# Input slabs in a near and a far part: 736 of 1032 tokens ahead of the query weights, the rest behind the second key weights

## The chip, the cores and the metric

One Trainium2 chip, 8 cores, one launch. The metric is device microseconds of the slowest core. Engines: TensorE (PE, with its weight loads as PEld), VectorE (DVE), ScalarE (ACT), GpSimd (POOL) and SyncE (SP), which issues most DMAs.

## The reference

One decoder layer for a prompt of 1024 tokens and 8 samples of 8 tokens (D_MODEL 1024): RMSNorm, one combined input projection, differential attention (branch A), three dilated sliding-window groups (B), a gated merge, an output projection and a SwiGLU FFN. What this change touches is only the first step:

```python
def rmsnorm(x, g):
    xf = x.astype(jnp.float32)
    y = xf * lax.rsqrt(jnp.mean(xf * xf, axis=-1, keepdims=True) + RMS_EPS)
    return (y * g.astype(jnp.float32)).astype(x.dtype)
...
def project(h, w_in, pos):
    z = h @ w_in
...
qa, ka, va, qb, kb, vb, ga, gb = project(rmsnorm(xp, mix_pre_norm[l]), w_in[l], pos_p)
```

## The kernel before, in words

Each core owns 128 prompt tokens and one sample of 8 tokens, and computes keys and values of all 1024 prompt tokens for itself. Its input `xT` is transposed: 8 slabs (k = 0..7) of 128 channels, one a partition, by 1032 tokens (1024 of the prompt, in an order of the core's own, then the sample's 8). The order puts the tokens that the first key section needs at the front: that section (dilated group 0) uses the columns up to token 736.

Projections of keys and values take each factor in two parts, x = hi + lo, rounded to fp32r: `h_hi`, `h_lo` for the input times gain, `w_hi`, `w_lo` for the weights, and three products (hi hi, lo hi, hi lo). Queries take unrounded factors for the core's own 136 tokens (`xg`). The norm's factor 1/rms comes later, on the results, so products start before the squares are summed.

The opening of function `prompt`, by engine:

- SP (L760 to L772) issues the gains, a first quarter of the weights of key section 0, slabs 0 and 1, the other three quarters, slabs 2 to 7, then `load(1)` (query section 0) and `load(2)` (key section 1, "the second key weights"), small tables, and then the loads of `LOAD_ORDER[3:]`, each behind `wait_until_free`. The slabs lie in buffers that later hold weights (`x_in`, L507): slabs 0, 1 in the buffer `IN_KEYS1`, 2, 3 in `IN_PROB`, 4 to 7 in `IN_PAGES0` and `IN_PAGES1`. A load into one of these waits until its two slabs are rounded, gained and squared (`s_sq`, `s_xg`, `s_lo`). `HOME_OF` gives the buffer of each load.
- ScalarE rounds weights (`split_slice`, L1201) and slabs (L1221 the sample's 8 columns, L1222 the other 1024), then squares slabs (`square`, L1212) into two buffers in turn, and evacuates results (`qT` L1254, first keys L1240, keys L1264).
- VectorE makes `w_lo` (L1392) and `h_lo` (L1413), and adds squares (`add_square`, L1404); a square may be at most two ahead of the adds.
- GpSimd makes `xg`, two instructions a slab (L849, L850).
- TensorE runs `first_keys` (L909): for each slab three packs of four products. Then the steps of one list, `prompt_schedule`, in order, which all engines follow: `("first",0,0)`, `("q",0,0)`, ... A product uses one of two banks in turn and waits until the product two before it is evacuated.

The start of that list, and the steps before which the next weights are split (`SPLITS_AT`; VectorE and ScalarE do a split when they come to that step):

```python
SPLITS_AT = LAST_PRODUCTS[:-1]
...
steps = [("first", 0, 0), ("q", 0, 0), ("first_out", 0, 0), ("q", 0, 1)] + squares(3, 4) + [("k", 1, 0)] + squares(4, 6)
steps += [("k", 1, 1)] + squares(6, 7) + q(1) + squares(7, 8)
steps += [("k", 2, 0), ("mean", 0, 0), ("k", 2, 1), ("q", 2, 0), ("table", 0, 0), ("q", 2, 1)]
```

In the texts q(n) and k(n,i) are the products of step `("q", n, ...)` and `("k", n, i)`; K2, Q1, Q2, V0 and so on are the weights of key, query and value sections; split(m) is the m-th split, so split(1) is that of the second key weights (K1) and split(2) that of K2.

Of the kernel before, what the change touches and what calls it, by code (L numbers as in the profile page):

```python
# [54 lines left out]
NEAR = 2 * P - WIN[0] // 4  # L55
TILE_STARTS = ((0, *range(NEAR, NEAR + 4 * P, P)), (0, P), (0, P))
# [153 lines left out]
def prompt_schedule():  # L210
# [148 lines left out]
    def squares(first, last):  # L359
        return [("square", k, 0) for k in range(first, last)]  # L360
# [10 lines left out]
    steps = [("first", 0, 0), ("q", 0, 0), ("first_out", 0, 0), ("q", 0, 1)] + squares(3, 4) + [("k", 1, 0)] + squares(4, 6)  # L371
    steps += [("k", 1, 1)] + squares(6, 7) + q(1) + squares(7, 8)
# [41 lines left out]
def prompt(nc, d, sb, ps, sem, keep, s_shift, s_out, block):  # L414
# [7 lines left out]
    with ctx:  # L422
# [75 lines left out]
        total, sq = val_flat[0][:, 0:TOK], [val_flat[u][:, (1 - u) * TOK:(2 - u) * TOK] for u in range(2)]  # L498
# [228 lines left out]
        def _(sp):  # L727
# [3 lines left out]
            def wait_until_free(l):  # L731
# [9 lines left out]
                else:  # L741
# [91 lines left out]
        def _(pool):  # L833
# [353 lines left out]
        def _(act):  # L1187
# [1032 lines left out]
```

## Time and profile before

| | us |
|---|---|
| median of 3 runs | 591.44 (590.06 to 592.3) |
| the profiled execution | 593.7 |
| its span, slowest core (core 0) | 591.9 |
| spans of the cores | 586.3 to 591.9 |
| TensorE busy in the span | 569.9 (96%) |
| VectorE, ScalarE, GpSimd busy | 272.9, 198.5, 92.0 |
| granted TensorE clock, mean of the core | 0.994 |

How to read the profile: times are us from the start of the span of the slowest core. In a timeline a row is one or several merged instructions: start, duration, engine, line, operation, out<-in, count, and in brackets how long the engine stood idle before and what released it. A matmul's printed duration overlaps the next one's, so the pace is read from the starts. "DMA to landing" is the time from issue to the semaphore of the transfer.

### The profile page before, as it was taken

To read this page: it belongs to the slowest core of one execution; us is meant where nothing else is said; L and a number is where in the kernel's file an instruction comes from. 1 tells how busy PE (TensorE), PEld (TensorE's weight loads), DVE (VectorE), ACT (ScalarE), POOL (GpSimd) and SP (SyncE) were. 2 spreads that over 40 slices of the span, in tenths; PEclk is the share of its full clock that TensorE was granted. 3 is DMA by queue.
4 is the path that set the end of the run, shared out by engine and by line. 5 is a ranking of instruction groups with operands and counts; after the bars stand their busy time and mean duration, and the time that the engine had idled before them with its cause. 6 is when DMAs were issued, how large, how long until landed. Compare 5 with 4: busy or idle time off the path is not lost.

```text
span 591.9 us, 11717 instructions; the slowest of 8 cores (586.3 to 591.9 us)
## 1 busy us (share of the span) xinstructions
PE 569.9 (96%) x4761; PEld 517.9 (87%) x4761; DVE 272.9 (46%) x700; ACT 198.5 (34%) x454; POOL 92.0 (16%) x116
## 2 busy tenths in 40 slices
PE   6899999899999999999999999999999999999994
PEld 6899989788897978888888888888889999999994
DVE  2686996514554246542574344654562722221002
ACT  3884434423422334342343333334344210001110
POOL 3700220121222233232122221000000000000000
PEclk9999999999999999999999999999999999999998
DMA  8998526642637767685555534069967688888970
GB/s 217 297 320 288 155 69 183 215 143 72 231 100 242 227 196 211 216 239 157 209 157 170 192 123 162 21 188 341 303 203 262 202 281 281 289 279 280 310 254 38
DMA packets 35221, 123.21 MB, mean 208 GB/s; under 512 B 6000, under 2 KB 10000, under 8 KB 32176
## 3 DMA queue, kind: packets, MB, share of 16 engines
q1 hardware_dynamic: 25344, 83.30, 42.6%
q0 software_dynamic: 9824, 39.17, 21.5%
q8 instruction: 38, 0.62, 0.4%
q14 instruction: 15, 0.12, 0.1%
HBM read 119.94 MB, written 7.96 MB: 216 GB/s over the span
## 4 chain that ended last, share of the span: by engine, by line
PE 85%; DVE 5%; DMA 4%; ACT 3%; issue 2%; SPq 1%; DVEq 0%; ACTq 0%
PE p_z L998 18%; PE p_z L978 16%; PE m_b L1905 13%; PE m_b L1921 7%; PE p_z L1109 5%; PE p_t L1060 4%; DMA p_kT<-w_sections 4%; PE p_z L968 4%; PE p_scores L1023 3%; PE m_b L1885 2%; PE p_z L1077 2%; PE p_z L1096 2%; PE p_t L1051 1%; PE p_z L992 1%; PE p_scores L1041 1%
## 5 line engine op out<-in xcount | busy, mean ns | idle before, releaser
L998 PE MATMUL p_z<-p_whi,h_hi 128*128 128x256 f32 x328 | 95.6, 292 | 0.6 <-ACT p_val L1285 0.5
L998 PE MATMUL p_z<-p_wlo,h_hi 128*128 128x256 f32 x328 | 92.0, 280 | 0.0
L998 PE MATMUL p_z<-p_whi,h_lo 128*128 128x256 f32 x328 | 91.9, 280 | 0.0
L1905 PE MATMUL m_b<-m_h,ring 128*128 128x136 f32 x672 | 78.2, 279 | 0.0
L1905 PEld LDWEIGHTS m_b<-m_h,ring 128*128 128x128 f32 x672 | 78.0, 190 | 0.0
L978 PE MATMUL p_z<-h_hi,p_whi 128*128 128x344 f32 (+1 forms) x224 | 73.0, 326 | 0.0
L978 PE MATMUL p_z<-h_hi,p_wlo 128*128 128x344 f32 (+1 forms) x224 | 70.4, 314 | 0.0
L978 PE MATMUL p_z<-h_lo,p_whi 128*128 128x344 f32 (+1 forms) x224 | 70.4, 314 | 0.0
L998 PEld LDWEIGHTS p_z<-p_whi,h_hi 128*128 128x128 f32 x328 | 61.8, 188 | 8.7 <-ACT p_val L1285 5.0
L998 PEld LDWEIGHTS p_z<-p_wlo,h_hi 128*128 128x128 f32 x328 | 61.8, 188 | 0.0
L998 PEld LDWEIGHTS p_z<-p_whi,h_lo 128*128 128x128 f32 x328 | 61.8, 188 | 0.0
L880 POOL DMA_INDIRECT p_pages<-cache_k,p_rows x32 | 31.3, 979 | 147.0 <-PE p_z L1077 129.1
L978 PEld LDWEIGHTS p_z<-h_hi,p_whi 128*128 128x128 f32 x224 | 42.2, 188 | 5.6 <-issue 4.1
L880 POOL DMA_INDIRECT p_pages<-cache_v,p_rows x32 | 31.9, 996 | 80.0 <-PE p_z L1096 42.1
L978 PEld LDWEIGHTS p_z<-h_hi,p_wlo 128*128 128x128 f32 x224 | 42.2, 189 | 0.0
L978 PEld LDWEIGHTS p_z<-h_lo,p_whi 128*128 128x128 f32 x224 | 42.2, 188 | 0.0
L1921 PE MATMUL m_b<-m_hid,ring 128*128 128x136 f32 x352 | 40.9, 279 | 0.0
L1921 PEld LDWEIGHTS m_b<-m_hid,ring 128*128 128x128 f32 x352 | 40.8, 190 | 0.0
L1285 ACT ACTIVATE p_val<-p_z,p_rstd 128x256 f32<-128x256 f32 x37 | 17.4, 471 | 46.3 <-PE p_z L998 46.2
L1392 DVE TENSOR_TENSOR p_wlo<-p_raw,p_whi 128x512 fp32r<-128x512 f32 x36 | 24.3, 690 | 15.7 <-ACT p_whi L1201 15.1
L1264 ACT ACTIVATE p_kT<-p_z 128x344 f32<-128x344 f32 (+1 forms) x28 | 12.4, 444 | 54.2 <-PE p_z L978 54.2
L1961 ACT ACTIVATE m_silu<-m_gate 128x136 f32<-128x136 f32 x22 | 7.0, 316 | 64.3 <-DVE m_gate L2049 64.2
(313 smaller groups left out, 912.3 us busy)
## 6 DMA issues: line engine op xcount, KB each, us to landing
ring<-w_own SPq DMA_DIRECT2D x90, 512.0 KB, 5.1
p_raw<-w_sections SPq DMA_DIRECT2D x13, 1024.0 KB
old_win_sample<-state_win POOLq DMA_DIRECT2D x8, 512.0 KB
p_kT<-w_sections SPq DMA_DIRECT2D x3, 1024.0 KB, 11.0
p_pages<-xT SPq DMA_DIRECT2D x4, 516.0 KB, 16.0
p_prob<-w_sections SPq DMA_DIRECT2D x2, 1024.0 KB, 7.6
p_pages<-w_sections SPq DMA_DIRECT2D x2, 1024.0 KB, 9.0
p_raw<-w_own SPq DMA_DIRECT2D x4, 512.0 KB, 5.3
```

The source lines that it names most:

```text
L880: pool.indirect_dma_start(pages[l % RING_A][:, j, :], None, src[:, :], bass.IndirectOffsetOnAxis(rows[:, g:g + 1], 0)).then_inc(s_page[l % ...
L968: mm = nc.tensor.matmul(z[:, 0:OWN], raw(l)[:, k, i * P:(i + 1) * P], xg[:, k, 0:OWN], start=(k == 0), stop=(k == KT - 1))
L978: mm = nc.tensor.matmul(z[:, 0:cols.stop - cols.start], a[:, k, half * P:(half + 1) * P], b[:, k, cols], start=(k == 0 and part_ == 0), st ...
L998: mm = nc.tensor.matmul(z[:, 0:CW], a[:, k, tok], b[:, k, :], start=(k == 0 and part_ == 0), stop=(k == KT - 1 and part_ == 2))
L1023: mm = nc.tensor.matmul(scores[:, c, b * P:(b + 4) * P], qT[half, h, 0:P], key_tiles(NG + h // 2, h % 2, half, b, 4), start=True, stop=True)
L1060: mm = nc.tensor.matmul(t[:, 0, :], aT[:, b, :], val[buf][:, at, half * P:(half + 1) * P], start=(b == 0), stop=(b == blocks_of(n) - 1))
L1109: mm = nc.tensor.matmul(z[:, 0:OWN], w[:, k * P:(k + 1) * P], h_own[:, k, 0:OWN], start=(k == 0), stop=(k == KT - 1))
L1264: nc.scalar.activation(dst, z[:, 0:cols.stop - cols.start], ACT.Copy).then_inc(s_evac, 1)
L1285: nc.scalar.activation(val[buf][:, at, :], z[:, 0:CW], ACT.Copy, scale=rstd_of(tiles_of(n)[i])).then_inc(s_evac, 1)
L1392: nc.vector.tensor_tensor(w_lo[:, ks, :], raw(l)[:, ks, :], w_hi[:, ks, :].bitcast(F32), ALU.subtract).then_inc(s_wlo, 1)
L1905: mm = nc.tensor.matmul(out, w[:, k * P:(k + 1) * P], h2[:, k, :], start=(k == 0), stop=(k == KT - 1))
L1921: mm = nc.tensor.matmul(out, w[:, k * P:(k + 1) * P], hid[:, f, :], start=(f == 0), stop=(f == FB - 1))
```

## The change

A slab's DMA brings only its first 736 tokens (`near`); the sample's 8 columns of all slabs come in one DMA into a tile of their own (`x_dec`) behind the first slab; the last 288 prompt tokens come for two slabs at once (`far`), behind `load(2)`. Rounding and squaring follow by parts: near parts in the opening, with all eight squares now in step `first` ahead of split(1); far parts in four steps `("far", p, 0)` of two roundings and one square of 2 x 288 columns. The steps `square` are gone. split(2) moves from step `("k", 1, 1)` to `("q", 1, 1)`, and Q1 and K2 exchange buffers, so that K2 goes to the home of slabs 0 and 1. GpSimd no longer gains the sample's columns; VectorE does it once for all slabs. TensorE's products are the same in number, shape and order.

```diff
+NEAR_END = NEAR + 4 * P
...
-SPLITS_AT = LAST_PRODUCTS[:-1]
+SPLITS_AT = [("q", 1, 1)] + LAST_PRODUCTS[1:-1]
-HOME_OF = [RAW0, RAW1, IN_KEYS0, IN_KEYS1, RAW0, RAW1, IN_PROB, IN_PAGES0, IN_PAGES1, RAW0, IN_KEYS1, RAW1, RAW0, IN_PROB]
+HOME_OF = [RAW0, RAW1, IN_KEYS0, RAW0, IN_KEYS1, RAW1, IN_PROB, IN_PAGES0, IN_PAGES1, RAW0, IN_KEYS1, RAW1, RAW0, IN_PROB]
...
-    steps = [("first", 0, 0), ("q", 0, 0), ("first_out", 0, 0), ("q", 0, 1)] + squares(3, 4) + [("k", 1, 0)] + squares(4, 6)
-    steps += [("k", 1, 1)] + squares(6, 7) + q(1) + squares(7, 8)
+    steps = [("first", 0, 0), ("q", 0, 0), ("first_out", 0, 0), ("q", 0, 1), ("far", 0, 0), ("k", 1, 0), ("far", 1, 0)]
+    steps += [("k", 1, 1), ("far", 2, 0), ("far", 3, 0)] + q(1)
...
-        total, sq = val_flat[0][:, 0:TOK], [val_flat[u][:, (1 - u) * TOK:(2 - u) * TOK] for u in range(2)]
+        total, sq = val_flat[0][:, 0:SEQ], [val_flat[u][:, (1 - u) * TOK:(1 - u) * TOK + SEQ] for u in range(2)]
+        FAR = SEQ - NEAR_END
+        far_total = taken(val_flat[1], TOK, 2, FAR)
+        far_sq = [taken(s, 0, 2, FAR) for s in sq]
...
+                    sp.wait_ge(s_far_sq, slabs // 2)
+                    sp.wait_ge(s_far_lo, slabs)
...
+            def near(k):
+                sp.dma_start(x_in[k][:, 0:NEAR_END], d["xT"][:, k, 0:NEAR_END]).then_inc(s_x[k], 16)
+            def far(p):
+                flat = (kT_flat, prob, page_flat[0], page_flat[1])[p]
+                sp.dma_start(flat[:, 0:2 * TOK].rearrange("p (j n) -> p j n", j=2)[:, :, NEAR_END:SEQ],
+                             d["xT"][:, 2 * p:2 * p + 2, NEAR_END:SEQ]).then_inc(s_xf[p], 16)
-            for k in range(2):
-                sp.dma_start(x_in[k], d["xT"][:, k, :]).then_inc(s_x[k], 16)
+            near(0)
+            sp.dma_start(x_dec[:, :, :], d["xT"][:, :, SEQ:TOK]).then_inc(s_x_dec, 16)
+            near(1)
-                sp.dma_start(x_in[k], d["xT"][:, k, :]).then_inc(s_x[k], 16)
+                near(k)
+            for p in range(KT // 2):
+                far(p)
...
+                            if k == 0 and p == 0 and step == 0:
+                                pe.wait_ge(s_dec_hi, 1)
+                            if k == 0 and p == 0 and step == 2:
+                                pe.wait_ge(s_dec_lo, 1)
...
+                    pe.wait_ge(s_far_tot, KT // 2)
...
-                nc.scalar.activation(dst, x_in[k], ACT.Square, scale=D ** -0.5).then_inc(s_sq, 1)
+                nc.scalar.activation(dst[:, 0:NEAR_END], x_in[k][:, 0:NEAR_END], ACT.Square,
+                                     scale=D ** -0.5).then_inc(s_sq, 1)
+            def round_far(p):
+                act.wait_ge(s_xf[p], 16)
+                for k in range(2 * p, 2 * p + 2):
+                    nc.scalar.activation(h_hi[:, k, DEC_T + NEAR_END:TOK], x_in[k][:, NEAR_END:SEQ], ACT.Copy,
+                                         scale=gain[:, k:k + 1]).then_inc(s_far_hi, 1)
+                if p == 0:
+                    act.wait_ge(s_sq, KT)
+                    act.wait_ge(s_tot, KT - 1)
+                if p >= 3:
+                    act.wait_ge(s_far_tot, p - 2)
+                flat = (kT_flat, prob, page_flat[0], page_flat[1])[p]
+                src = flat[:, 0:2 * TOK].rearrange("p (j n) -> p j n", j=2)[:, :, NEAR_END:SEQ]
+                dst = far_total if p == 0 else far_sq[p % 2]
+                nc.scalar.activation(dst, src, ACT.Square, scale=D ** -0.5).then_inc(s_far_sq, 1)
...
-                nc.scalar.activation(h_hi[:, k, 0:DEC_T], x_in[k][:, SEQ:TOK], ACT.Copy, scale=gain[:, k:k + 1])
-                nc.scalar.activation(h_hi[:, k, DEC_T:TOK], x_in[k][:, 0:SEQ], ACT.Copy,
+                nc.scalar.activation(h_hi[:, k, DEC_T:DEC_T + NEAR_END], x_in[k][:, 0:NEAR_END], ACT.Copy,
+                if k == 0:
+                    act.wait_ge(s_dec_xg, 1)
+                    nc.scalar.activation(h_hi[:, :, 0:DEC_T], xg[:, :, P:OWN], ACT.Copy).then_inc(s_dec_hi, 1)
+            nc.scalar.activation(x_dec[:, :, :], x_dec[:, :, :], ACT.Square, scale=D ** -0.5).then_inc(s_dec_sq, 1)
...
-                elif kind == "square":
-                    square(n)
+                elif kind == "far":
+                    round_far(n)
...
-                nc.vector.tensor_tensor(total, total, sq[k % 2], ALU.add).then_inc(s_tot, 1)
+                near = slice(0, NEAR_END)
+                nc.vector.tensor_tensor(total[:, near], total[:, near], sq[k % 2][:, near], ALU.add).then_inc(s_tot, 1)
+                if k == 0:
+                    dve.wait_ge(s_x_dec, 16)
+                    nc.vector.tensor_tensor(xg[:, :, P:OWN], x_dec[:, :, :], gain.unsqueeze(2).broadcast_to([P, KT, DEC_T]),
+                                            ALU.mult).then_inc(s_dec_xg, 1)
-                for dst, src in ((slice(0, DEC_T), slice(SEQ, TOK)), (slice(DEC_T, TOK), slice(0, SEQ))):
-                    ins = nc.vector.scalar_tensor_tensor(h_lo[:, k, dst], x_in[k][:, src], gain[:, k:k + 1],
-                                                         h_hi[:, k, dst].bitcast(F32), ALU.mult, ALU.subtract)
-                ins.then_inc(s_lo, 1)
+                nc.vector.scalar_tensor_tensor(h_lo[:, k, DEC_T:DEC_T + NEAR_END], x_in[k][:, 0:NEAR_END], gain[:, k:k + 1],
+                                               h_hi[:, k, DEC_T:DEC_T + NEAR_END].bitcast(F32), ALU.mult,
+                                               ALU.subtract).then_inc(s_lo, 1)
+                if k == 0:
+                    dve.wait_ge(s_dec_hi, 1)
+                    nc.vector.tensor_tensor(h_lo[:, :, 0:DEC_T], xg[:, :, P:OWN], h_hi[:, :, 0:DEC_T].bitcast(F32),
+                                            ALU.subtract).then_inc(s_dec_lo, 1)
...
+                    dve.wait_ge(s_dec_sq, 1)
+                    dve.wait_ge(s_set, 4)
+                    nc.vector.tensor_reduce(total_dec[:, 0:DEC_T], x_dec[:, :, :].rearrange("p k t -> p t k"), AX.X,
+                                            ALU.add).then_inc(s_td, 1)
+                    for k in range(1, KT):
+                        add_square(k)
-                    for k in (1, 2):
-                        add_square(k)
-                elif kind == "square":
-                    add_square(n)
-                    if n == KT - 1:
-                        dve.wait_ge(s_tot, KT - 1)
-                        dve.wait_ge(s_set, 4)
-                        nc.vector.tensor_copy(total_dec[:, 0:DEC_T], total[:, SEQ:TOK]).then_inc(s_td, 1)
+                elif kind == "far":
+                    for k in range(2 * n, 2 * n + 2):
+                        dve.wait_ge(s_far_hi, k + 1)
+                        nc.vector.scalar_tensor_tensor(h_lo[:, k, DEC_T + NEAR_END:TOK], x_in[k][:, NEAR_END:SEQ],
+                                                       gain[:, k:k + 1], h_hi[:, k, DEC_T + NEAR_END:TOK].bitcast(F32),
+                                                       ALU.mult, ALU.subtract).then_inc(s_far_lo, 1)
+                    dve.wait_ge(s_far_sq, n + 1)
+                    if n >= 1:
+                        if n >= 2:
+                            dve.wait_ge(s_far_tot, n - 1)
+                        nc.vector.tensor_tensor(far_total, far_total, far_sq[n % 2], ALU.add).then_inc(s_far_tot, 1)
+                    if n == KT // 2 - 1:
+                        dve.wait_ge(s_far_tot, n)
+                        nc.vector.tensor_tensor(total[:, NEAR_END:SEQ], far_total[:, 0, :], far_total[:, 1, :],
+                                                ALU.add).then_inc(s_far_tot, 1)
```

ScalarE from the rounding of the last slab (`h_hi`) over squares (`p_val`) and split(1) (`p_whi`) to the emptying of q(0,0) (`p_qT`), before:

```order
L1222 ACTIVATE h_hi<-p_pages,norm_gains 128x1024
L1212 ACTIVATE p_val<-p_kT 128x1032 x2
L1212 ACTIVATE p_val<-p_prob 128x1032
L1201 ACTIVATE p_whi<-p_kT 128x512 x4
L1254 ACTIVATE p_qT<-p_z 128x136
```

And of the change:

```order
L1273 ACTIVATE h_hi<-p_pages,norm_gains 128x736 x2
L1278 ACTIVATE p_x_dec<-p_x_dec 128x64
L1247 ACTIVATE p_val<-p_kT 128x736 x2
L1247 ACTIVATE p_val<-p_prob 128x736 x2
L1247 ACTIVATE p_val<-p_pages 128x736 x4
L1236 ACTIVATE p_whi<-p_kT 128x512 x4
L1309 ACTIVATE p_qT<-p_z 128x136
```

Eight shorter squares instead of three stand ahead of split(1).

ScalarE from q(0,1) (`p_qT`) to k(2,0), before; `p_whi<-p_raw` is split(2).

```order
L1254 ACTIVATE p_qT<-p_z 128x136
L1212 ACTIVATE p_val<-p_prob 128x1032
L1264 ACTIVATE p_kT<-p_z 128x264
L1212 ACTIVATE p_val<-p_pages 128x1032 x2
L1201 ACTIVATE p_whi<-p_raw 128x512 x4
L1264 ACTIVATE p_kT<-p_z 128x264
L1212 ACTIVATE p_val<-p_pages 128x1032
L1254 ACTIVATE p_qT<-p_z 128x136 x2
L1212 ACTIVATE p_val<-p_pages 128x1032
L1264 ACTIVATE p_kT<-p_z 128x264
```

And of the change, from the far step 1; `p_whi<-p_kT` is split(2).

```order
L1319 ACTIVATE p_kT<-p_z 128x264
L1254 ACTIVATE h_hi<-p_prob,norm_gains 128x288 x2
L1264 ACTIVATE p_val<-p_prob 128x576
L1319 ACTIVATE p_kT<-p_z 128x264
L1254 ACTIVATE h_hi<-p_pages,norm_gains 128x288 x2
L1264 ACTIVATE p_val<-p_pages 128x576
L1254 ACTIVATE h_hi<-p_pages,norm_gains 128x288 x2
L1264 ACTIVATE p_val<-p_pages 128x576
L1309 ACTIVATE p_qT<-p_z 128x136
L1236 ACTIVATE p_whi<-p_kT 128x512 x4
L1309 ACTIVATE p_qT<-p_z 128x136
L1319 ACTIVATE p_kT<-p_z 128x264
```

split(2) stands behind both evacuations of k(1,·), the far steps and q(1,0).

SP from the load of the second key weights (`p_kT<-w_sections`) to that of K2, in the change:

```order
L742 DMA p_kT<-w_sections 128x2048
L780 DMA p_kT<-xT 128x2x288
L780 DMA p_prob<-xT 128x2x288
L780 DMA p_pages<-xT 128x2x288 x2
L796 DMA p_dprob<-c_rope_c 128x144
L796 DMA p_dval<-c_rope_s 128x144
L798 DMA ident<-c_ident 128x128
L798 DMA p_decsum<-c_dec_sum 128x8
L798 DMA p_newmask<-c_new_mask 128x8
L798 DMA p_comp<-c_comp 128x2
L742 DMA p_raw<-w_sections 128x2048
L742 DMA p_kT<-w_sections 128x2048
```

Four DMAs of far parts are new there. The last two rows are Q1's load and K2's; before, Q1's went to `p_kT` and K2's to `p_raw`.

## Rows read from the trace of the kernel before

**Rows 1.** The page, sections 1 and 4: busy time, and shares of the chain that ended last.

```profile
PE 569.9 (96%) x4761; PEld 517.9 (87%) x4761; DVE 272.9 (46%) x700; ACT 198.5 (34%) x454; POOL 92.0 (16%) x116
...
PE 85%; DVE 5%; DMA 4%; ACT 3%; issue 2%; SPq 1%; DVEq 0%; ACTq 0%
```

**Rows 2.** Waits of TensorE over the span: who waited for whom, us, times, longest.

```profile
PE p_scores L909 <- ACT h_hi L1222: 5.8, 2, 2.9
```

**Rows 3.** Timeline of TensorE, 8 to 66 us: start, us, what, [idle before <-releaser].

```profile
12.35 0.76 PE L909 MATMUL p_scores<-h_hi,p_wlo 128*128 128x376 f32 x4
12.95 0.77 PE L909 MATMUL p_scores<-h_lo,p_whi 128*128 128x376 f32 x4
16.66 0.86 PE L909 MATMUL p_scores<-h_hi,p_whi 128*128 128x376 f32 x4 [2.94 <-ACT h_hi L1222]
...
28.37 3.95 PE L968 MATMUL p_z<-xg,p_raw 128*128 128x136 f32 x32
32.35 0.39 PE L978 MATMUL p_z<-h_hi,p_whi 128*128 128x264 f32 x1
...
40.64 2.12 PE L968 MATMUL p_z<-xg,p_kT 128*128 128x136 f32 x16 [0.36 <-ACT p_kT L1264]
42.51 0.37 PE L978 MATMUL p_z<-h_hi,p_whi 128*128 128x264 f32 x1
```

**Rows 4.** Timeline of ScalarE, 4 to 66 us.

```profile
8.19 0.30 ACT L1221 ACTIVATE h_hi<-p_kT,norm_gains 128x8 fp32r<-128x8 f32 x1 [2.09 <-DMA p_kT<-xT]
...
15.27 0.30 ACT L1221 ACTIVATE h_hi<-p_prob,norm_gains 128x8 fp32r<-128x8 f32 x1 [1.47 <-DMA p_prob<-xT]
...
24.66 0.30 ACT L1221 ACTIVATE h_hi<-p_pages,norm_gains 128x8 fp32r<-128x8 f32 x1 [0.61 <-DMA p_pages<-xT]
24.87 1.14 ACT L1222 ACTIVATE h_hi<-p_pages,norm_gains 128x1024 fp32r<-128x1024 f32 x1
25.91 2.00 ACT L1212 ACTIVATE p_val<-p_kT 128x1032 f32<-128x1032 f32 x2
...
29.94 2.19 ACT L1201 ACTIVATE p_whi<-p_kT 128x512 fp32r<-128x512 f32 x4 [1.08 <-DMA p_kT<-w_sections]
```

**Rows 5.** DMA packets from 415 to 417 us, and the share of SP's queue.

```profile
DMA packets 1201, 0.24 MB, mean 119 GB/s; under 512 B 860, under 2 KB 1191, under 8 KB 1201
...
q1 hardware_dynamic: 1201, 0.24, 87.1%
```

**Rows 6.** Timeline of GpSimd, 4 to 66 us.

```profile
26.29 1.35 POOL L849 TENSOR_SCALAR xg<-p_pages,norm_gains 128x8 f32<-128x8 f32 x1
27.62 0.60 POOL L850 TENSOR_SCALAR xg<-p_pages,norm_gains 128x128 f32<-128x128 f32 x1
```

**Rows 7.** ScalarE by form, 8 to 46 us: count, busy us, mean ns, idle before.

```profile
L1212 ACT ACTIVATE p_val<-p_pages 128x1032 f32<-128x1032 f32 x4 | 4.3, 1072 | 0.1
L1201 ACT ACTIVATE p_whi<-p_raw 128x512 fp32r<-128x512 f32 x7 | 4.0, 617 | 1.9 <-DMA p_raw<-w_sections 1.9
```

**Rows 8.** VectorE by form, 8 to 46 us.

```profile
L1404 DVE TENSOR_TENSOR p_val<-p_val 128x1032 f32<-128x1032 f32 x7 | 8.6, 1231 | 1.2 <-ACT p_val L1212 0.9
...
L1392 DVE TENSOR_TENSOR p_wlo<-p_raw,p_whi 128x512 fp32r<-128x512 f32 x7 | 4.6, 686 | 1.1 <-ACT p_whi L1201 1.1
```

**Rows 9.** Timeline of VectorE, 4 to 66 us.

```profile
35.90 3.91 DVE L1404 TENSOR_TENSOR p_val<-p_val 128x1032 f32<-128x1032 f32 x3 [0.21 <-ACT p_val L1212]
```

**Rows 10.** Timeline of SP's DMA issues, 0 to 130 us.

```profile
28.31 4.36 SPq L729 DMA_DIRECT2D p_raw<-w_sections  x2
35.89 0.33 SPq L729 DMA_DIRECT2D p_prob<-w_sections  x1
```

**Rows 11.** The page, section 6: DMA issues, KB each, median us to landing.

```profile
ring<-w_own SPq DMA_DIRECT2D x90, 512.0 KB, 5.1
...
p_prob<-w_sections SPq DMA_DIRECT2D x2, 1024.0 KB, 7.6
```

**Rows 12.** Timeline of SP's DMA issues, 385 to 425 us.

```profile
400.63 11.10 SPq L822 DMA_DIRECT2D x_own<-xT  x1
```

More of the change, by code:

```diff
@@ L356, in scaled_in_time @@
         return out
-    def squares(first, last):
-        return [("square", k, 0) for k in range(first, last)]
     def rope_q(*sections):
@@ L444, in prompt @@
         k_dec = sb(ctx, "p_kdec", [DEC_T, 2, P])
+        x_dec = sb(ctx, "p_x_dec", [P, KT, DEC_T])
         dec_part = sb(ctx, "p_decpart", [P, CW])
@@ L520, in prompt @@
         s_x = [sem(f"p_x_in{k}") for k in range(KT)]
+        s_xf = [sem(f"p_x_far_in{p}") for p in range(KT // 2)]
+        s_x_dec = sem("p_x_of_the_sample_in")
+        s_dec_xg = sem("p_sample_gained")
+        s_dec_hi = sem("p_sample_hi")
+        s_dec_lo = sem("p_sample_lo")
+        s_dec_sq = sem("p_sample_squared")
+        s_far_hi = sem("p_far_hi")
+        s_far_lo = sem("p_far_lo")
+        s_far_sq = sem("p_far_squared")
+        s_far_tot = sem("p_far_added")
         s_hi = sem("p_hi")
@@ L848, in _ @@
                 pool.wait_ge(s_x[k], 16)
-                nc.gpsimd.tensor_scalar(xg[:, k, P:OWN], x_in[k][:, SEQ:TOK], gain[:, k:k + 1], None, ALU.mult)
                 nc.gpsimd.tensor_scalar(xg[:, k, 0:P], x_in[k][:, 0:P], gain[:, k:k + 1], None, ALU.mult).then_inc(s_xg, 1)
@@ L868, in _ @@
             pool.wait_ge(s_sq, KT)
+            pool.wait_ge(s_far_sq, KT // 2)
+            pool.wait_ge(s_far_lo, KT)
             for l, step in enumerate(duos):
@@ L966, in _ @@
                     pe.wait_ge(s_xg, KT)
+                    pe.wait_ge(s_dec_xg, 1)
                     for k in range(KT):
@@ L973, in _ @@
                     half, cols, _ = key_piece(n, i)
+                    if n == NG and i == 0:
+                        pe.wait_ge(s_far_lo, KT)
                     for k in range(KT):
@@ L1231, in _ @@
                 if kind == "first":
-                    for k in range(3):
+                    for k in range(KT):
                         square(k)
```

## The prediction

> **What bounds the kernel now.** I read the page first: TensorE is busy for 569.9 of 591.9 us and holds 85% of the chain that ended last [rows 1]. So a change pays only where TensorE waits, and a gain made at the start is kept only if TensorE then has no new gap before it reaches work that is unchanged. Next, the waits of TensorE: the longest group is 5.8 us, first-key products waiting for ScalarE's rounded slabs (L1222) [rows 2]. Its timeline shows these in the opening: the products of slabs 0 and 1 end at 13.7, those of slab 2 begin at 16.66, six slabs run without a gap to 28.37, the query products take 3.95 us, and the second key products, k(1,0), begin at 32.35, with no gap after q(0) [rows 3]. Then comes one gap of 0.36 us at 40.64, and k(2,0) at 42.51. After k(2,0) the change leaves every engine's order as it was.
>
> ScalarE's timeline shows why 32.35: it rounds the last slab at 24.87, squares three slabs, waits 1.08 us for the second key weights, splits them in 2.19 us, and only then empties q(0,0), whose bank k(1,0) needs [rows 4]. So before the change k(1,0) has two limits that meet within 0.1 us: TensorE's own queue and the landing of these weights at 29.94. The row of the split names the second as what ended ScalarE's wait.
>
> **The change, part by part.**
>
> *Bytes ahead of the last slab.* A slab shrinks from 516 to 368 KB (736 of 1032 columns), eight of them by 1184 KB; the sample's own DMA puts 32 KB back. Between the first slab's use at 8.19 and the last's at 24.66 [rows 4] 768 + 7 x 516 = 4380 KB landed, 266 KB/us. So 1152 KB less is 4.3 us.
>
> *The sample's DMA.* It has 128 x 8 rows of 32 bytes, 1024 packets, and stands ahead of the second slab. The same pattern occurs once, at L822, together with 1024 rows of 512 bytes: in 415 to 417 us, 1201 packets, 860 of them small, took 87.1% of 16 engines [rows 5], 2 x 16 x 0.871 / 1201 = 23 ns each. 1024 of them cost 1.5 us of the queue. Bounds: 0.1 us (32 KB at the rate of the slabs) and 2.0 us (all of that stretch). I take 1.5, the like packets' row. The Trainium skill, "DMA: Bandwidth & Descriptors", Specifications, says that line rate wants at least 512 bytes and gives some 27 GiB/s an engine; an estimate by that page, with each packet priced as 512 bytes, is 1.1 us, and the last slab would land 0.4 us sooner. The trace agrees in kind, 119 GB/s in that stretch.
>
> So the last slab lands at 24.66 - 4.3 + 1.5 = 21.9 us.
>
> *First-key products.* The third slab, which ended the gap, was used at 15.27. 3 x 148 - 32 = 412 KB less is 1.55 us, and the sample's packets take 1.5 back: 15.2. Rounding is now one instruction: 1.14 us for 1024 columns [rows 4], 0.9 for 736 by the slope between the square and the 512-column copy below, where the pair took the time from 15.27 to TensorE's start at 16.66. TensorE now starts near 16.1. The six slabs took 11.71 us; without any wait, 18 packs of 0.60 [rows 3] are 10.8. It ends between 26.9 and 27.8, so q(0) ends near 31.2, about 1.1 us earlier. GpSimd's eight small gains (the last 1.35 us) go [rows 6]; it finished at 28.22, just inside the old start of q(0), and now is no limit. The sample's five small instructions lie in the gap before the third slab.
>
> *Squares moved ahead of the split.* Before, three squares stood on ScalarE ahead of split(1); now all eight do, and on VectorE all seven adds. A square of 1032 columns takes 1.07 us and one of 512-column copies 0.62 [rows 7], so 736 columns take 0.81; an add takes 1.231 for 1032 and 512 columns take 0.69, so 0.92, and three chained adds took 3.91, 0.07 more each: 0.99 [rows 8, 9]. With two buffers, squares can be only two ahead of the adds, so VectorE sets the pace. Last rounding ends 22.8; first two squares 24.4; seven adds to 31.2; the last square ends at 30.0. Then the split, 2.2 us, then q(0,0) is emptied: k(1,0) starts at 32.4. That is the old 32.35. The DMA that bounded it now lands near 28 and is covered; what is late next is this chain. **TensorE gains 1.1 us and then stands idle for 1.2.**
>
> *Emptying the first keys* waits for VectorE's fourth slice, now 33.7; ScalarE ends q(0,1) near 35.3, just when k(1,0) ends. No loss taken, up to 0.5.
>
> *Far steps and K2.* The second split, K2's, moves from before k(1,1)'s emptying to after q(1,0)'s, behind four far steps. On ScalarE one is two roundings of 288 columns (0.33 each by the pace of back-to-back rows) and a square of 576 (0.57), 1.3 us. From 35.2: far(0) to 36.5, k(1,0), far(1) to 38.0, k(1,1) (ends 38.2 as before), far(2) to 39.8, far(3) to 41.1. VectorE: two roundings of 288 (0.5 each) and an add of 576 (0.75), so far(3) and the last add end at 42.8, and K2's first slice 0.69 later. TensorE, which ends q(1,1) at 42.3, starts **k(2,0) at 43.5 for 42.51: 1.0 us late.** K2's weights go to the home of slabs 0 and 1, so SP may issue their load only after far(0), 36.6; before, it was the first of the two issued from 28.31 [rows 10]. The queue is nearly empty then: 6.2 MB to the second key weights, 1.2 of far parts and 1.3 more end near 34 to 37. The page's row for 512 KB is 5.1 us [rows 11], so landing near 41.8. Split(2) needs it by 42.2. Covered, by 0.4 us.
>
> *SP's queue past it.* Q2, V0, Q3 and V1 stand behind K2's load; V0 is issued near 38.2 for 35.89 [rows 10]. Its split begins only behind k(2,0), which lasts 2.9 us (24 products, as k(1,0)'s) and so now ends at 46.4, and 38.2 + 7.6 [rows 11] is 45.8: covered. After that all waits follow TensorE.
>
> **Sum.** 1.1 earlier, 1.2 idle, and 1.1 for the second gap: +1.0 us. The profiled execution took 593.7 us (span 591.9, 1.8 around it), so 594.7 of its kind; it lies 2.3 above the median of the runs, 591.44, so 592.4 us there.
>
> **Rivals.**
> *A, the forecast:* the chains of squares and far parts take the place of the DMA wait. For it: its pieces are all plain work with rows of their own, and ScalarE's slack ahead of split(1) is only 1.08 us while four squares and their adds are put there. 592.4.
> *B, part of the head start is kept.* If the sample's packets cost nothing, the last slab lands at 20.4 and both chains run 1.5 us earlier; if rounding of far parts runs inside the old waits, k(2,0) starts at 41.1 on TensorE's own time. 1.4 us less than before: 590.0. Against it: adds and squares are counted from plain rows.
> *C, slower: K2's load is late.* Issued at 36.6, and with the 7.6 us of the like load into p_prob [rows 11] it lands at 44.2, the first slices need 1.3 more, and k(2,0) starts at 45.5: +3.0, 594.4. It decides from a landing after 42.2. For it: it is a row of the same size of load; against it: that one had others ahead of it in the queue.
> *D, it doesn't start earlier:* SP's issue of 1024 rows or the queue's depth holds back the slabs behind it (L822 took 11.1 us to issue at 400.63, with more in the queue [rows 12]). Then the first products end where they did, and the chains begin 1 us later: 593.4. Against it: at 2 us the queue holds three transfers.
>
> **Numbers.** A 0.55, B 0.20, C 0.15, D 0.10. The measurement of this kernel tells about 0.5% (3.0 us) from no change, so A, B and D are within it, and C lies on its edge. Faster by over that wants 588.5, below B by more than the 1.4 us that the three runs spread to a side: 0.05. Slower wants 594.4: half of C and some of A and D: 0.13. The rest is 0.82. Range: B less 1.0, and C with 1.2 for the spread of runs: 589.0 to 595.6.
>
> **What would show it.** Right: first-key products end near 27.3; TensorE idle about 1.2 us before k(1,0), with ScalarE's q(0,0) behind split(1) as its releaser; the second key weights no longer waited for; k(2,0) near 43.5, waiting on VectorE's split. Wrong: k(1,0) before 31.5 (the squares cost less than counted), a DMA as the releaser of split(2) (C), the third slab after 16.7 (D), or a different gap after 50 us, where I expect none.

## The result, and the profile after

The changed kernel takes **596.16 us** (median of 14 runs) against 591.75 us (14 runs) for the kernel before beside it: ratio **1.0088** [1.0061, 1.0114], so 0.9% slower, 5.2 us. That is over the end of my range (595.6). Its profiled execution took 597.78 us with a span of 596.0 (core 7, the slowest), against 593.7 and 591.9 before. In some executions cores of a die run at a lower clock: ratios leave these out and medians keep them, and e5 to e8 have no others and e1 only one (596.65 us), so these five have no ratio, and of their traces I read cores 2 to 7 (e1) and 4 to 7 (e5 to e8) only.

First the page of after, sections 1 and 2 (busy time, granted clock in 40 slices) and 4 (shares of the chain that ended last):

```profile
PE 572.9 (96%) x4761; PEld 522.4 (88%) x4761; DVE 274.4 (46%) x706; ACT 199.8 (34%) x460; POOL 85.6 (14%) x108
...
PEclk8997999999999999999999999999999999999998
...
PE 84%; DVE 6%; DMA 3%; ACT 3%; issue 2%; SPq 2%; DVEq 0%; ACTq 0%
```

Same number of matmuls as in [rows 1], but 3.0 us more busy time: TensorE waits more, and it also works more slowly somewhere; the fourth slice of the clock, 45 to 60 us, shows a 7. Waits of TensorE (who waited for whom, us, times, longest):

```profile
PE p_z L1013 <- DVE p_wlo L1447: 4.2, 1, 4.2
PE p_scores L940 <- ACT h_hi L1273: 2.4, 2, 1.6
PE p_z L1013 <- ACT p_qT L1309: 1.6, 1, 1.6
```

The wait for rounded slabs is shorter than in [rows 2] (2.4 for 5.8, and 1.4 for the sample's rounding, L1277), and two waits stand in its place. Their places, TensorE's timeline (start, us, what, [idle before <-releaser]), answering [rows 3]:

```profile
17.14 0.86 PE L940 MATMUL p_scores<-h_hi,p_whi 128*128 128x376 f32 x4 [1.65 <-ACT h_hi L1273]
...
27.97 3.87 PE L1001 MATMUL p_z<-xg,p_raw 128*128 128x136 f32 x32
33.45 0.39 PE L1013 MATMUL p_z<-h_hi,p_whi 128*128 128x264 f32 x1 [1.61 <-ACT p_qT L1309]
...
39.74 3.87 PE L1001 MATMUL p_z<-xg,p_raw 128*128 128x136 f32 x32
47.85 0.47 PE L1013 MATMUL p_z<-h_hi,p_whi 128*128 128x264 f32 x1 [4.24 <-DVE p_wlo L1447]
...
52.37 1.84 PE L975 MATMUL p_t<-ones,p_val 128*128 128x2 f32 x16
```

k(2,0) starts at 47.85 for 42.51, and lasts 4.5 us (to 52.37) where it lasted 3.0. ScalarE shows who is late, answering [rows 4]:

```profile
22.75 0.91 ACT L1273 ACTIVATE h_hi<-p_pages,norm_gains 128x736 fp32r<-128x736 f32 x1 [0.49 <-DMA p_pages<-xT]
...
30.33 0.82 ACT L1247 ACTIVATE p_val<-p_pages 128x736 f32<-128x736 f32 x1 [0.21 <-DVE p_val L1460]
31.06 2.17 ACT L1236 ACTIVATE p_whi<-p_kT 128x512 fp32r<-128x512 f32 x4
...
42.51 0.67 ACT L1264 ACTIVATE p_val<-p_pages 128x576 f32<-128x576 f32 x1
43.08 0.26 ACT L1309 ACTIVATE p_qT<-p_z 128x136 f32<-128x136 f32 x1
46.36 2.19 ACT L1236 ACTIVATE p_whi<-p_kT 128x512 fp32r<-128x512 f32 x4 [3.01 <-DMA p_kT<-w_sections]
```

Split(1) at 31.06 no longer waits for a transfer, as predicted. But split(2) at 46.36 does: 3.01 us for K2's weights. SP's issues, and the stretches beside them (columns: us, then busy us and count on PE, PEld, DVE, ACT, POOL, then TensorE's granted clock, DMA share, GB/s):

```profile
27.68 0.43 SPq L742 DMA_DIRECT2D p_raw<-w_sections  x1
38.26 0.33 SPq L742 DMA_DIRECT2D p_kT<-w_sections  x1
38.63 0.43 SPq L742 DMA_DIRECT2D p_raw<-w_sections  x1
```

```profile
36.00:38.00 2.00, 1.90 (x16) 1.69 (x15) 0.87 (x2) 2.00 (x7) 0.00 (x0) 1.00 0.00 0
38.00:40.00 2.00, 2.00 (x19) 2.00 (x18) 1.18 (x4) 1.86 (x6) 0.00 (x0) 1.00 0.00 0
40.00:42.00 2.00, 2.00 (x20) 2.00 (x19) 1.75 (x4) 2.00 (x5) 0.00 (x0) 1.00 0.57 205
...
44.00:46.00 2.00, 0.00 (x0) 0.00 (x0) 0.53 (x2) 0.00 (x0) 0.00 (x0) 1.00 0.84 258
...
48.00:50.00 2.00, 2.00 (x10) 2.00 (x11) 1.51 (x3) 0.71 (x3) 0.00 (x0) 0.50 0.98 295
50.00:52.00 2.00, 2.00 (x13) 2.00 (x12) 0.00 (x0) 0.00 (x0) 0.00 (x0) 0.66 0.90 291
...
56.00:58.00 2.00, 2.00 (x11) 2.00 (x11) 1.56 (x5) 1.01 (x2) 0.60 (x2) 0.50 0.99 332
```

What to see: between 36 and 40 the DMA engines move nothing at all. Until 38.26 that is because SP stands at the wait for far(0) (10.6 us between its issues); behind the issue of K2's load it takes another 2.4 us until the first bytes move. Then the loads issued behind it share the engines: from the first bytes to K2's landing 1.7 MB are moved, for the 1.05 MB of K2. The load is there 8.1 us after its issue:

```profile
p_kT<-w_sections SPq DMA_DIRECT2D x1, 1024.0 KB, 8.1
```

And behind 4.24 us without a matmul the granted clock is 0.50, which is 1.2 GHz for 2.4, in 48 to 50 and again in 56 to 58.

Core 7 is the worst. Medians over the eight cores of one execution each, us, read from TensorE's and ScalarE's timelines ("k(2,0) lasts" is to the products of mean; "rest" is from k(2,0) to the end of the span, and has in it whatever happens later). e9 is the changed kernel again, e2 to e12 are described below:

| | third slab rounded | q(0) | k(1,0) | split(2) | k(2,0) | k(2,0) lasts | rest |
|---|---|---|---|---|---|---|---|
| before | 14.59 | 28.31 | 32.05 | 37.9 | 42.28 | 3.0 | 545.2 |
| after | 15.08 | 28.05 | 32.75 | 43.59 | 45.09 | 4.4 | 547.1 |
| e9 | 14.80 | 28.02 | 31.90 | 43.05 | 44.55 | 4.3 | 546.4 |
| e10 | 14.27 | 26.63 | 31.27 | 41.08 | 43.14 | 3.0 | 544.9 |
| e11 | 14.23 | 27.12 | 31.35 | 37.77 | 42.17 | 3.0 | 545.4 |
| e12 | 14.52 | 26.96 | 31.68 | 37.46 | 41.85 | 3.0 | 545.0 |
| e2 | 14.40 | 27.23 | 31.76 | 43.37 | 45.23 | 3.0 | 545.5 |
| e3 | 14.94 | 27.77 | 31.75 | 43.57 | 49.73 | 3.7 | 545.9 |
| e4 | 15.95 | 29.77 | 33.39 | 38.77 | 43.15 | 3.0 | 545.2 |

So the loss has two parts of a like size: by the medians, which add up to 4.7 of the 5.2 us, k(2,0) starts 2.8 us later (5.4 on core 7), and 1.9 us (3.0 on core 7) come after it. On core 7 the second part is k(2,0) itself, 1.5 longer, and the products from mean to the next query weights, 6.51 for 4.96: the clock. Over the cores of after, rest is 544.8 where neither stretch is longer (cores 0 and 2), 546.2 and 546.3 (cores 3, 6), 547.9 to 548.1 (cores 1, 4, 5, 7).

### The profile page after: what moved, and what is told of

It reads as the page before. It is cut to its first block, busy times and chain, and to the rows that moved or that the text cites. A ratio compares the mean times of both kernels' runs of the same rounds, so it can differ in the third digit from the quotient of the medians.

```text
span 596.0 us, 11747 instructions; the slowest of 8 cores (588.4 to 596.0 us)
## 1 busy us (share of the span) xinstructions
PE 572.9 (96%) x4761; PEld 522.4 (88%) x4761; DVE 274.4 (46%) x706; ACT 199.8 (34%) x460; POOL 85.6 (14%) x108
## 4 chain that ended last, share of the span: by engine, by line
PE 84%; DVE 6%; DMA 3%; ACT 3%; issue 2%; SPq 2%; DVEq 0%; ACTq 0%
PE p_z L1033 17%; PE p_z L1013 17%; PE m_b L1981 13%; PE m_b L1997 7%; PE p_z L1144 5%; PE p_t L1095 4%; PE p_z L1001 3%; PE p_scores L1058 3%; PE m_b L1961 2%; PE p_z L1131 2%; DMA p_pages<-xT 2%; PE p_z L1112 2%; PE p_t L1086 1%; DMA p_kT<-w_sections 1%; SPq L776 1%
## 5 line engine op out<-in xcount | busy, mean ns | idle before, releaser
L1013 PE MATMUL p_z<-h_hi,p_whi 128*128 128x344 f32 (+1 forms) x224 | 74.3, 332 | 6.0 <-DVE p_wlo L1447 4.2
L1013 PE MATMUL p_z<-h_lo,p_whi 128*128 128x344 f32 (+1 forms) x224 | 71.9, 321 | 0.0
L1013 PE MATMUL p_z<-h_hi,p_wlo 128*128 128x344 f32 (+1 forms) x224 | 71.7, 320 | 0.0
L1013 PEld LDWEIGHTS p_z<-h_hi,p_whi 128*128 128x128 f32 x224 | 43.6, 195 | 11.5 <-issue 7.7
L1013 PEld LDWEIGHTS p_z<-h_hi,p_wlo 128*128 128x128 f32 x224 | 43.6, 195 | 0.0
L1013 PEld LDWEIGHTS p_z<-h_lo,p_whi 128*128 128x128 f32 x224 | 43.5, 194 | 0.0
L907 POOL DMA_INDIRECT p_pages<-cache_v,p_rows x32 | 30.7, 959 | 78.0 <-PE p_z L1131 40.7
L1319 ACT ACTIVATE p_kT<-p_z 128x344 f32<-128x344 f32 (+1 forms) x28 | 12.4, 445 | 56.4 <-PE p_z L1013 56.3
L1447 DVE TENSOR_TENSOR p_wlo<-p_raw,p_whi 128x512 fp32r<-128x512 f32 x32 | 22.0, 691 | 15.7 <-ACT p_whi L1236 15.1
## 6 DMA issues: line engine op xcount, KB each, us to landing
b_kT<-win_kT SPq DMA_DIRECT2D x1, 1664.0 KB, 12.4
```

The lines of the kernel that those rows point to most:

```text
L907: pool.indirect_dma_start(pages[l % RING_A][:, j, :], None, src[:, :], bass.IndirectOffsetOnAxis(rows[:, g:g + 1], 0)).then_inc(s_page[l % ...
L1013: mm = nc.tensor.matmul(z[:, 0:cols.stop - cols.start], a[:, k, half * P:(half + 1) * P], b[:, k, cols], start=(k == 0 and part_ == 0), st ...
L1319: nc.scalar.activation(dst, z[:, 0:cols.stop - cols.start], ACT.Copy).then_inc(s_evac, 1)
L1447: nc.vector.tensor_tensor(w_lo[:, ks, :], raw(l)[:, ks, :], w_hi[:, ks, :].bitcast(F32), ALU.subtract).then_inc(s_wlo, 1)
```

## The experiments

**My theory** after the result: K2's load is issued too late, because its home is now the one that far(0) frees, and the rest follows from it: split(2) late, a gap, a lower clock. **Rivals:** the chain of squares and far parts is late by itself whatever the DMA does; or the sample's 1024 small packets cost more than I took.

**e1: K2's load in another home.** K2 and Q2 exchange homes: K2's load goes into RAW1, which q(0) frees, and Q2's, the load behind it, into the home of slabs 0 and 1, where it waits for far(0); nothing else:

```
-HOME_OF = [RAW0, RAW1, IN_KEYS0, RAW0, IN_KEYS1, RAW1, IN_PROB, ...
+HOME_OF = [RAW0, RAW1, IN_KEYS0, RAW0, RAW1, IN_KEYS1, IN_PROB, ...
```

> The changed kernel with one edit: K2 is loaded where the first query weights were (free once q(0) is done), and Q2 takes the home of slabs 0 and 1. Theory (the loss is K2's load, tied to the far step): it is issued near 32 us instead of 38.3, lands by 38 to 40, ScalarE no longer waits for it, the gap of TensorE before k(2,0) shrinks from 4.2 to 1 to 1.5 us, the clock stays at full rate there, and the ratio to the kernel before falls from 1.009 to 1.000 to 1.003. Rival (queue and memory are so loaded by the eight cores that K2 lands late wherever it is put, or the chain of squares is the larger part): the ratio stays at 1.006 or above.

No ratio. On cores 2 to 7 of its trace split(2) waits for no DMA, the gap ahead of k(2,0) is 1.70 us, the mean clocks are 0.995 to 0.997 and the spans 587.3 to 590.7. The single run of 596.65 us, no faster than the changed kernel, can't settle it; e10 is the same program, with nine runs behind its ratio.

**e2: the gap filled.** Everything as in after, and ahead of k(2,0) 14 more products of the constant ones, into a bank that nobody reads then:

```
+FILL = 14
...
+                    if n == 2 and i == 0:
+                        for _ in range(FILL):
+                            nc.tensor.matmul(t_ps[1][:, 0, :], keep["ones"][:, :], keep["ones"][:, :], start=True, stop=True)
```

> The changed kernel with 14 products of ones put on TensorE ahead of k(2,0), about 3.2 us of work in the gap of 2.3 to 4.2 us. Theory (half of the loss is the clock, which fell to 0.50 after the gap on cores 1, 3, 4, 5, 6 and 7): no granted clock below 0.9 between 44 and 58 us, k(2,0) takes 3.0 us instead of 4.5, and the kernel is 2 to 3 us faster than the changed one though it does more: ratio to the kernel before 1.003 to 1.006. Rival (the clock costs nothing in the end, as later waits absorb it): ratio 1.009 or above.

Ratio 1.0082 [1.0046, 1.0117], from three runs, for after's 1.0088; I expected 1.003 to 1.006, and the interval still holds the upper end of that. In the trace the step is as expected: k(2,0) starts where it did (median 45.23) and lasts 3.0 us on all eight cores, rest has the median 545.5. So a filled gap does keep the clock through k(2,0); but the time of the whole shows no clear gain. The filling has a price of its own: its 14 products are 28 rows and take 3.34 us. Where k(2,0) waits for VectorE's part of split(2), it starts 0.8 us after that part does; here, on cores 1, 3, 4, 5 and 6, it starts 1.5 to 2.1 us after it, since TensorE is still at the filling: 0.7 to 1.3 us lost. Core 5 on top of that was late from the start in that execution (third slab at 17.16, k(2,0) at 48.02), and is the slowest. Two cores (0 and 6) have the longer stretch behind the mean all the same (6.36 and 6.49). I can't say from this what the lower clock costs in the median of runs.

**e3: only the late load, in the kernel before.** SP waits for k(1,1)'s products ahead of K2's load:

```
+                if l == 4:
+                    sp.wait_ge(s_z, product("k", 1, 1))
```

> The kernel before with one wait added on SP: K2's load is issued only after k(1,1), near 38.3 us instead of 28.3 to 33. Theory: this alone makes the loss: K2 lands near 46, TensorE stands idle for 4 us or more (k(1,1)'s bank is emptied only after the split there), the clock falls on some cores, ratio 1.008 to 1.014. Rival (the loss is in the near and far parts themselves): ratio below 1.004.

Ratio 1.0148 [1.0109, 1.0186], from three runs, a little over what I expected and above the changed kernel's. Issued at 38.80 on core 3, landing 6.8 us later; ScalarE and TensorE of core 3, the slowest:

```profile
45.63 2.19 ACT L1203 ACTIVATE p_whi<-p_raw 128x512 fp32r<-128x512 f32 x4 [7.10 <-DMA p_raw<-w_sections]
```

```profile
48.15 4.00 PE L970 MATMUL p_z<-xg,p_kT 128*128 128x136 f32 x16 [7.57 <-ACT p_kT L1266]
```

The late load alone, without any other part of the change, gives the same picture. The wait is longer, because in the order of before k(1,1)'s emptying stands behind the split and q(1,1) behind that. Those 16 products took 4.00 us for 2.12 in [rows 3]: the lower clock again, 0.50 from 44 to 52 us on this core. As in e1, the load behind K2's (Q2's) moves with it.

**e4: only the sample's DMA, in the kernel before:**

```
+                if k == 0:
+                    sp.dma_start(x_dec[:, :, :], d["xT"][:, :, SEQ:TOK]).then_inc(s_x_dec, 16)
```

> The kernel before with the DMA of 1024 rows of 32 bytes added behind slab 0 (its data is not used). Theory of the prediction: it takes 1.5 us of the queue, so slabs 1 to 7 and the second key weights land 1.5 us later, and the ratio is 1.0015 to 1.003. Rival (it costs twice that, for small rows and the blocked issue behind them): slabs land 2.5 to 3 us later, ratio 1.004 to 1.006.

Ratio 1.0033 [0.999, 1.0075], unclear. In the trace the third slab is rounded 1.36 us later than before (15.95 for 14.59), the last 1.0 later, and q(0) starts 1.46 later. The same opening without this DMA, in e3, differs from before by 0.35 and 0.54, so 1.5 us was about right, and the rival that puts the loss on these packets falls: they are paid before q(0), where after is not late.

**e5 to e8, four orders beside each other.** e5 is e1 again. e6 is e1 with five of the eight squares put back behind split(1), VectorE's split(1) ahead of its adds, and far(0) and far(1) one step later each:

```
-                    for k in range(KT):
+                    for k in range(3):
                         square(k)
...
+    steps = [("first", 0, 0), ("q", 0, 0), ("first_out", 0, 0), ("q", 0, 1), ("near", 3, 0), ("near", 4, 0),
+             ("k", 1, 0), ("near", 5, 0), ("near", 6, 0), ("near", 7, 0), ("far", 0, 0)]
+    steps += [("k", 1, 1), ("far", 1, 0), ("far", 2, 0), ("far", 3, 0)] + q(1)
```

e7 is e1 with split(2) put back ahead of far(2) and far(3):

```
-SPLITS_AT = [("q", 1, 1)] + LAST_PRODUCTS[1:-1]
+SPLITS_AT = LAST_PRODUCTS[:-1]
...
-    steps += [("k", 1, 1), ("far", 2, 0), ("far", 3, 0)] + q(1)
+    steps += [("k", 1, 1), ("far", 2, 0), ("q", 1, 0), ("far", 3, 0), ("q", 1, 1)]
```

e8 is e1 with the sample's DMA issued by GpSimd at its start in place of SP:

```
-            sp.dma_start(x_dec[:, :, :], d["xT"][:, :, SEQ:TOK]).then_inc(s_x_dec, 16)
...
+            pool.dma_start(x_dec[:, :, :], d["xT"][:, :, SEQ:TOK]).then_inc(s_x_dec, 16)
```

> The same kernel as e1 (the changed one with K2 loaded where the first query weights were), for a clean timing: its cores on the undisturbed die had spans of 587.5 to 590.7 us, no wait of ScalarE for K2, a gap of 1.70 us before k(2,0) and clocks of 0.995 to 0.997. Theory: ratio to the kernel before 0.997 to 1.003, that is, K2's place holds all of the loss. Rival (something later in the kernel is slower too): 1.005 or above.

> As e1, and three squares ahead of the split of the second key weights instead of eight, the other five after q(0,1) and k(1,0). Theory (my step on the squares: they hold k(1,0) by 0.3 to 2.1 us): k(1,0) begins within 0.3 us of q(0)'s end; the squares and adds then stand ahead of split(2), so the gap before k(2,0) grows by about what was won, to 3 us, and the total stays within 0.2% of e1. Rival (the chain of squares is only shifted off the path): the gap before k(2,0) stays 1.7 us, and the kernel is 1.5 us faster than e1.

> As e1, with split(2) back at k(1,1), ahead of the far steps 2 and 3. Theory: the gap of 1.70 us before k(2,0) is ScalarE's and VectorE's far steps standing ahead of split(2), so it falls to below 0.6 us, if K2 has landed (6 to 8 us after 32 us); V0, Q3 and V1 are issued a few us later and split(3) may wait up to 1 us. 0.5 to 1.5 us faster than e1, ratio 0.996 to 1.001. Rival (K2's landing sets it again): ScalarE waits for K2, gap above 1.5 us.

> As e1, with the sample's DMA of 1024 small rows issued by GpSimd on its own queue instead of SP's. Theory (1.5 us of the SP queue's time, and of the issues blocked behind it): slabs 1 to 7 arrive about 1.5 us earlier than in e1, unless the sample itself comes later than slab 1; q(0) begins 1 us earlier, k(1,0) as well. Rival (the cost is the packets on the 16 engines, whoever issues them): no difference beyond 0.3 us.

No ratios. On cores 4 to 7 too the granted clock is 0.81 for much of 28 to 46 us, so q(0) takes 4.1 to 4.4 us in e5 for 3.6, and TensorE, being slower, waits less than it would at 1.00. e5 has a gap of 0.94 to 1.48 us ahead of k(2,0), and k(2,0) lasts 3.0. **e6** has k(1,0) right behind q(0), so the squares were what k(1,0) waited for; but the same work now stands ahead of split(2), and the gap is 3.25 to 3.93. Core 4:

```profile
45.42 2.18 ACT L1237 ACTIVATE p_whi<-p_raw 128x512 fp32r<-128x512 f32 x4
```

No DMA is waited for there: ScalarE and VectorE are the bound, k(2,0) starts at 47.58, and lasts 4.3 to 4.6 us on these cores. So a chain of plain work alone can make such a gap, and the clock behind it falls to 0.50 as in after. **e7** has no gap ahead of k(2,0); split(2) starts at 36.98 to 40.78. **e8**: third slab at 12.30 to 15.73 for 13.40 to 16.23 in e5, q(0) at 24.09 to 28.32 for 26.72 to 28.25; inside the spread of the cores, so these traces leave theory and rival open.

**e9 to e12, the main ones beside each other,** on one chip with 35 runs of the kernel before (median 591.29): after again, e1 again, e7 again, and e7 with e8's edit.

> The changed kernel itself, as the yardstick for the three beside it on this chip: ratio to the kernel before 1.006 to 1.011, a gap of 1.7 to 4.5 us before k(2,0), ScalarE waiting for K2, and clock drops behind it on most cores.

> e1 once more: K2's place alone changed. Theory: 0.6 to 1.1% faster than the changed kernel beside it, 0.997 to 1.002 of the kernel before; gap 1.70 us, no wait for K2. Rival: at least 1.004 of the kernel before.

> e7 once more: split(2) ahead of far steps 2 and 3, K2 in the place of the first query weights. Theory: no gap before k(2,0), 1 us faster than e10, 0.996 to 1.000 of the kernel before. Rival: what is won is lost to V0's later load (ScalarE waits for it before split(3)): the same as e10.

> e7 and e8 together: no gap before k(2,0) and the sample's DMA on GpSimd's queue. Theory: the best of these, 0.993 to 0.999 of the kernel before, q(0) starting 1 us earlier than in e11. Rival: the start of q(0) does not move, same as e11.

| | against before | median us |
|---|---|---|
| e9: after | 1.0079 [1.0047, 1.011] | 596.87 |
| e10: K2's load in RAW1 | 1.0023 [0.9988, 1.0057] | 594.81 |
| e11: and split(2) ahead of far(2), far(3) | 1.0000 [0.9969, 1.003] | 592.63 |
| e12: and the sample's DMA by GpSimd | 1.0008 [0.9983, 1.0033] | 592.8 |

The ratios rest on 8, 9, 8 and 11 runs. e10 on core 7, SP, ScalarE and TensorE:

```profile
26.24 3.89 SPq L742 DMA_DIRECT2D p_raw<-w_sections  x2
```

```profile
40.66 2.18 ACT L1236 ACTIVATE p_whi<-p_raw 128x512 fp32r<-128x512 f32 x4
```

```profile
42.73 0.36 PE L1013 MATMUL p_z<-h_hi,p_whi 128*128 128x264 f32 x1 [1.70 <-DVE p_wlo L1447]
```

K2's load is issued together with the one ahead of it, as in [rows 10]; ScalarE starts the split the moment the far steps are done, 5.7 us sooner than in after; the gap is 1.70 us on all eight cores, and k(2,0) lasts 3.0 us on all. This exchange of two entries in a table takes the ratio from 1.0079 to 1.0023, 3.3 us of the 4.7; the two intervals overlap at their ends, but six of e10's nine runs are below the lowest of e9's eight. What is left in the trace is that gap, and e11 removes it: no idle time ahead of k(2,0) on any core, 42.17 for 43.14, and the time of before. By the time alone e11 can't be told from e10, nor e10 from before. e12's q(0) is at 26.96 for e11's 27.12: no gain by GpSimd's queue can be seen, as e8's rival said. No version beats the kernel before.

## Why the prediction was wrong, by its own steps

- **Last slab at 21.9, 2.8 us sooner than 24.66:** it is rounded at 22.75 on core 7, but 24.66 is core 0 of before, and each is the latest core of its execution. By the medians over the cores it goes from 23.4 to 21.2, 2.2 us sooner, and 2.3 to 2.9 sooner in e9, e2, e11 and e10, the same up to there. So bytes and packets together were priced about right. On the cores of after the third slab is rounded up to 2.4 us apart, and nothing finer can be told.
- **q(0) 1.1 us earlier:** 0.3 in the profile of after and in e9, but 1.1 to 1.7 in e2, e10, e11 and e12, which are the same up to there but for the sample's DMA in e12; e3, which up to there is the kernel before, differs from it by 0.5. The direction is right; its size can't be told better than that. One reason is a term that the prediction left out: it took the six slabs at full clock. From the third slab to q(0) the products take 10.8 us on cores 3, 4, 5 and 7 of after, but 12.2 to 13.6 on cores 0, 1, 2 and 6, whose granted clock is 0.50 for some us there; four cores of before have that too (1, 4, 6, 7: 12.4 to 12.6, the others 11.2 to 11.7).
- **Squares put k(1,0) at 32.4, where it was:** median 32.75 and 31.9 in the changed kernel, 31.3 to 31.8 in the others, 32.05 before. Right, with the releaser as named on five of eight cores (ScalarE's q(0,0) behind split(1), L1309, idle 0.63 to 1.61 for 1.2), and e6 shows that it is the squares; on the other three TensorE, at its lower clock, came as late by itself.
- **Far steps put k(2,0) 1.0 us late:** right. (The three terms of the sum, 1.1 earlier, 1.2 idle and 1.1 idle, come to 1.2 later; the 1.0 is that of the starts, 43.5 for 42.51.) With the DMA out of the way (e10) it is 0.9 late by the medians, with a gap of 1.70 on TensorE and VectorE's split as the releaser.
- **K2's load, "Covered, by 0.4 us": this is the step that failed.** Its issue came as predicted (35.4 to 38.3 over the cores, median 36.9, for 36.6). Its landing did not: I priced 1024 KB by the row of a 512 KB load, 5.1 us, and where ScalarE waited for it, it took 5.9 to 8.1 (median 7.3), so that split(2) started at 43.6 in the median, not at 42.2. The 7.6 us of rival C, the row of the same size of load in [rows 11], was the right one: C put k(2,0) at 45.5, and it stands at 45.1 in the median, at 47.85 on core 7. I gave C 0.15, and "the queue is nearly empty then" as the reason against it, which did not make the load quicker: on all eight cores the DMA engines had moved nothing for 2 us before the issue, the first bytes still came 0.8 to 2.4 us behind it, and the loads behind K2's took their share. An estimate by the Trainium skill, "DMA: Bandwidth & Descriptors", Anatomy of one DMA, which fits 2.0 us and the bytes at 436 GB/s to transfers that GpSimd issues, would have been 4.4 us; this load, issued by SP with another 0.4 us behind it, took 8.1 at 205 to 315 GB/s, and the measurement decides.
- **"After that all waits follow TensorE", "a different gap after 50 us, where I expect none":** no new gap, but the clock, which no case of mine priced. C at 594.4 and the 1.9 us of the rest (547.1 for 545.2) make 596.3, and 596.16 was measured. This sum fits, but in part by luck: it adds medians over cores to a time that the slowest core sets, and e2 could not confirm the second term by the time. So the late load is what made the gap long, and the clock, put at nothing, is what took the time from C's 594.4 out of my range.
- **Rivals:** B did not come (no part of the head start is kept at k(2,0); in e11 and e12 0.1 and 0.4 us are). D did not come: the first products do not end later.

So the main cause is shown: 0.0056 of a ratio of 0.0079 hang on the homes of K2 and Q2, with the clock that follows from the gap; the load of Q2 is moved too in every version, but the wait that goes is the one for K2. The other 0.0023 are within e10's interval; that they hang on the place of split(2) is seen in the traces (1.0 us at k(2,0)) and not shown by the time. Why the saving of the start is worth nothing is seen in e11 and e12: k(1,0) starts 0.4 to 0.7 us sooner than before, since squares and split stand between it and the slabs, and k(2,0) starts 0.1 to 0.4 sooner, since split(2), and behind it the emptying that q(1,1) waits for, stands behind two far steps: from k(1,0) to split(2) it is 6.2 us on five of e11's cores, for 5.6 to 5.9 before on the seven that waited for no DMA. **Open:** what the clock alone is worth in time; why the first bytes of K2's load come 0.8 to 1.0 us behind its issue on cores 0, 2, 4 and 6 and 1.6 to 2.4 us on cores 1, 3, 5 and 7; and the spread of the slabs between cores.

## What to carry to other kernels

When a buffer's home changes, follow it to the load that waits for it: here the exchange of two entries in a table tied a load of 1 MB to a step 9 us later and let the queue run dry, and that outweighed everything the change was about. Price a landing by a row of the same size, and take "covered by 0.4 us" as not covered when landings of such loads lie 2.2 us apart, as here. Read a step on all cores before pricing it: the slowest core of one execution, beside the slowest of another, mixes the change with the spread between cores. A gap on TensorE of some us can cost again in clock behind it, so a case with such a gap wants its own term.

## What the runs showed of the hardware that I had not expected

- **The clock behind a gap.** In after the granted clock fell to 0.50 (1.2 GHz) behind k(2,0)'s gap on six of eight cores, with gaps of 2.09 to 4.24 us, and k(2,0) took 4.3 to 4.5 us for 3.0. On core 2, gap 1.71, it did not fall, but neither did it on core 0, gap 3.42; in e10, gap 1.70, it stayed on all eight. The length of the gap alone does not settle it. In e3, on core 3, the clock fell within the gap of 7.57 us (0.89 in 42 to 44, 0.50 from 44). The Trainium skill, "TensorE: Matmul & The Clock Gate", Part 1, says that the throttled state is the default one and that activity releases it; 0.50 behind idle time and 1.00 again in 52 to 54 us, on core 7, agree with it; the next point is a drop with TensorE busy.
- **The lower clock came again** with no idle time just ahead of it: 56 to 58 us in after, and in e10 core 5, where only the gap of 1.70 had been. What TensorE did before each were the 24 products of mean, of two columns each (on core 7 of after 52.37 to 54.3, the drop from 54.8). It is not the change's own: before has it on one core of eight (core 2, from mean to the next query weights 6.32 us for 4.95), after on four (1, 4, 5 and 7: 6.49 to 6.51), e10 and e11 on one. Core 5 of e10:

```profile
48.00:50.00 2.00, 2.00 (x12) 2.00 (x13) 1.60 (x3) 0.90 (x2) 1.10 (x2) 0.68 1.03 299
50.00:52.00 2.00, 2.00 (x11) 2.00 (x10) 1.60 (x4) 0.92 (x2) 0.21 (x1) 0.50 0.95 315
```

- **An idle DMA queue is no quick one.** 1024 KB landed 5.9 to 8.1 us after issue, with a second load issued 0.4 us behind, though the DMA engines had moved nothing for at least 2 us before; in e3 it took 6.8. Of this 0.8 to 2.4 us passed until the first bytes, and 1.4 to 2.1 MB were moved from there to the landing.
